# A hybrid encoder trunk: the recurrent mixer's triangular inverses turned by TensorE, masks applied when a product is read, and later adaLN loads and rows

## The edit

- In the recurrent mixer only the inverse `r_Z` is grown. Its transpose `r_X` is made at each level by TensorE (`tr`) and copied by ScalarE.
- The level's mask is put on the product when VectorE reads it from PSUM (`product`), and no longer on the matrix ahead of it (`ns` is gone). The masks are drawn for the turned position.
- The key and query products with the same left side are one product of 128 columns (`both`, `r_key_query`), which VectorE reads with two masks.
- The transpositions, bonus sums and products with the values, ahead of the levels before, stand between the products and the growth of a level (`beside`). The bonus sums use the banks of `psum_acc`.
- Four adaLN loads of layer 0 come three loads later; rows of the adaLN sums are turned into columns two steps after they are made, not one, and VectorE splits one more unit ahead of reading them; 26 products, not 20, are run for warming at the start.

```diff
+        r_N, r_Arb, r_X = (carve(18432 + 2048 * i, NE, CH) for i in range(3))
+        r_GH = arena[:, 18432:24576].rearrange("p (a e d) -> p e a d", a=3, e=NE)[:, :, 0:3:2, :]
+        r_F2 = carve(8192, KD, HD)
+        r_key_query = arena[:, 6144:14336].rearrange("p (a x) -> p a x", a=2)
...
-                    if l == 0 and i < 4:
-                        load_ada(0, 16 + i)
+                    if l == 0 and 3 <= i < 7:
+                        load_ada(0, 13 + i)
...
             def reduced_at(k, parts):
 
+                if k - 2 in parts:
+                    rows_as_columns()
                 if k in parts:
                     part_as_rows(*parts[k])
-                if k - 1 in parts:
-                    rows_as_columns()
...
-                    b = open_bank("dve")
-                    close_bank("dve", mm(b[:, :], halves[:, :], arena[:, 8192 + NB * j:8192 + NB * (j + 1)]))
+                    close_aux(mm(open_aux()[:, :], halves[:, :], arena[:, 8192 + NB * j:8192 + NB * (j + 1)]))
...
+                def both(pair, lh):
+
+                    n = jobs["aux"]
+                    pe.wait_ge(aux_free, n)
...
+                        k, tt = 4 * pair + e // 2, e % 2
+                        for q in range(2):
+                            b = psum_acc[(n + 2 * (e // 4) + q) % 4]
+                            for par in range(2):
+                                c = tokens(2 * tt + par)
+                                o = b[half(par), e % 4 * P:(e % 4 + 1) * P].rearrange("p (a d) -> p a d", a=2)
+                                last = mm(o, lh[half(q), k, c], r_key_query[half(q), :, k * S + c.start:k * S + c.stop])
+                            if e % 4 == 3:
+                                close_aux(last)
...
-                def product(pair, lv):
-                    pe.wait_ge(ns_ready, 2 * lv + pair + 1)
-                    read_out("dve", zj[pair])
-                    pj[pair] = crossed("act", pair, r_Ns, lambda pr, E: r_Z[pr, E, :])
-                    mark[("product", pair, lv)] = jobs["act"]
-
-                def grow(pair, lv):
-                    read_out("act", pj[pair])
-                    if pair in xj:
-                        pe.wait_ge(aux_free, xj[pair])
-                    zj[pair] = uncrossed("dve", pair, r_X, lambda pr, E: r_P[pr, E, :])
-                    if lv < 5:
-                        xj[pair] = each("aux", pair, r_P, lambda pr, E: r_X[pr, E, :])
...
-                def cross(pair):
-
-                    read_out("dve", zj[pair])
-                    b = open_aux()
-                    for e in range(8):
-                        E = 8 * (2 * pair + 1) + e
-                        for h in range(2):
-                            pr = half(h)
-                            last = mm(b[half(1 - h), e * CH:(e + 1) * CH], r_Z[pr, E, :], ident[pr, pr])
-                    return close_aux(last)
...
+                grown, N_read, P_read, X_read = {}, {}, {}, {}
+
+                def product(lv, pair):
+
+                    if lv == 1:
+                        read_out("act", N_read[pair])
+                        pe.wait_ge(inverse_ready, 2 * pair + 2)
+                    else:
+                        pe.wait_ge(aux_free, grown[pair])
+                    for h in range(2):
+                        b = open_bank("dve")
+                        for i in range(8):
+                            for odd in range(2):
+                                E = 16 * pair + 2 * i + odd
+                                last = mm(b[half(odd), i * CH:(i + 1) * CH], r_N[half(h), E, :], r_Z[half(h), E, :])
+                        P_read[pair] = close_bank("dve", last)
+                    for s in range(2):
+                        b = open_bank("act")
+                        for m in range(4):
+                            E = 8 * (2 * pair + s) + 2 * m
+                            last = tr(b[:, m * P:(m + 1) * P], r_Z[:, E:E + 2, :].rearrange("p e d -> p (e d)"))
+                        X_read[pair] = close_bank("act", last)
+
+                def grow(lv, pair):
+
+                    read_out("dve", P_read[pair])
+                    read_out("act", X_read[pair])
+                    for odd in range(2):
+                        b = open_aux()
+                        for i in range(8):
+                            for h in range(2):
+                                last = mm(b[half(h), i * CH:(i + 1) * CH], r_X[half(odd), 16 * pair + 2 * i + h, :],
+                                          r_P[half(odd), 16 * pair + 8 * h + i, :])
+                        grown[pair] = close_aux(last)
+
+                def beside(lv):
+
+                    if lv < 3:
+                        both(lv - 1, Ki)
+                    elif lv == 3:
+                        each("act", 0, r_before, value)
+                        each("act", 1, r_before, value)
+                    else:
+                        turned(r_k if lv == 4 else r_s)
+                        bonus(2 * lv - 8)
+                        bonus(2 * lv - 7)
                 pe.wait_ge(r_v2p, 2)
-                mark["N", 0] = gram("act", 0, KKd, Bi)
-                mk = [gram("aux", 0, Ki, KKd)]
-                mark["N", 1] = gram("act", 1, KKd, Bi)
-                mk.append(gram("aux", 1, Ki, KKd))
+                both(0, Bi)
+                N_read[0] = gram("act", 0, KKd, Bi)
                 turned(r_v)
-                flip(0)
+                both(1, Bi)
+                N_read[1] = gram("act", 1, KKd, Bi)
                 turned(r_xsA)
-                flip(1)
-                for pair in range(2):
-                    cross(pair)
-                    bonus(2 * pair)
-                    bonus(2 * pair + 1)
-                    pe.wait_ge(aux_free, mk[pair])
-                    each("act", pair, r_before, value)
-                for pair in range(2):
-                    gram("aux", pair, Bi, Rd)
-                for pair, src in ((0, r_k), (1, r_s)):
-                    turned(src)
-                    gram("aux", pair, Ki, Rd)
-                product(0, 1)
                 for lv in range(1, 6):
-                    if lv > 1:
-                        grow(1, lv - 1)
-                    product(1, lv)
-                    grow(0, lv)
-                    if lv < 5:
-                        product(0, lv + 1)
-                grow(1, 5)
+                    product(lv, 0)
+                    product(lv, 1)
+                    beside(lv)
+                    grow(lv, 0)
+                    grow(lv, 1)
...
-            keep_busy(20)
+            keep_busy(26)
...
-                    stream(first_unit("down2", l, 0) + k + UNITS)
+                    stream(first_unit("down2", l, 0) + k + 1 + UNITS)
...
+                def both(pair, near, near_mask, far):
+
+                    for i in range(2):
+                        for q in range(2):
+                            b = take_aux()[:, :].rearrange("p (e a d) -> p e a d", e=4, a=2)
+                            E = slice(8 * (2 * pair + q) + 4 * i, 8 * (2 * pair + q) + 4 * i + 4)
+                            tell(V.tensor_tensor(near[:, E, :], b[:, :, 0, :], every(near_mask, 4), ALU.mult))
+                            give_aux(V.tensor_tensor(far[:, E, :], b[:, :, 1, :], every(upto_c[:, :], 4), ALU.mult))
+
+                def first_inverses(pair):
+                    both(pair, r_Z, level[:, 0, :], r_Arb)
                     for u in (2 * pair, 2 * pair + 1):
+                        tell(V.tensor_tensor(unit(r_Z, u), unit(r_Z, u), every(eye_c[:, :]), ALU.add), inverse_ready)
+
+                def product(lv, pair):
+                    for h in range(2):
+                        b = take()
+                        give(V.tensor_tensor(unit(r_P, 2 * pair + h), blocks(b), every(level[:, lv, :]), ALU.mult))
+
+                def grow(pair):
+                    for odd in range(2):
                         b = take_aux()
-                        give_aux(V.tensor_tensor(unit(dst, u), blocks(b), every(m[:, :]), ALU.mult))
-
-                def ns(pair, lv):
-                    for s in range(2):
-                        u = 2 * pair + s
-                        tell(V.tensor_tensor(unit(r_Ns, u), unit(r_N, u), every(level[:, lv, :]), ALU.mult), ns_ready if s else dve_step)
...
+                        v = r_Z[:, 16 * pair + odd:16 * pair + 16:2, :]
+                        give_aux(V.tensor_tensor(v, v, blocks(b), ALU.add))
+
+                def beside(lv):
+
+                    if lv < 3:
+                        both(lv - 1, r_before, before_c[:, :], r_upto)
+                    elif lv > 3:
+                        bonus(2 * lv - 8)
+                        bonus(2 * lv - 7)
+                first_inverses(0)
+                first_inverses(1)
                 for lv in range(1, 6):
-                    for pair in range(2):
-                        if lv < 5:
-                            dve.wait_ge(act_full, mark[("product", pair, lv)])
```

(147 more changed lines are left out.)

1 line of the change is left out of this document (removed).

## The computation

```python
for i in range(DEPTH):                          # 4
    mod = (silu(c) @ ada_w[i] + ada_b[i])[:, None, :]
    sh1, sc1, gt1, sh2, sc2, gt2 = split(mod, 6)
    x = x + (1 + gt1) * mixer_i(rms_norm(x, norm1_w[i]) * (1 + sc1) + sh1)
    h = rms_norm(x, norm2_w[i]) * (1 + sc2) + sh2
    x = x + (1 + gt2) * (silu(h @ w1) * (h @ w3)) @ w2

# layer 1, the recurrent mixer: 16 heads of 64, a state of 64 x 64 per head
sa = einsum('bhij,bhj->bhi', state, -kk_t)
state = state * w_t + sa (x) bb_t + v_t (x) k_t
y_t = einsum('bhij,bhj->bhi', state, r_t)
```

## Baseline

| | us |
|---|---|
| median of three | 1776.16 |
| the profiled execution, its own time | 1787.37 |
| its span in the trace | 1785.6 |
| TensorE busy (matmul) | 1701.8 (95%) |
| VectorE busy | 1317.5 (74%) |
| ScalarE busy | 884.5 (50%) |
| read from HBM | 343.91 MB, 193 GB/s |

### Profiler output for the unedited kernel

How to read it: one execution, slowest core, us unless ns; L and a number is a source line. 1 busy time by engine, 2 the same in 40 slices (tenths; PEclk the granted TensorE clock), 3 DMA queues, 4 the chain that set the end, 5 groups by cost and what they waited for, 6 DMA issues and landing times.

```text
span 1785.6 us, 37847 instructions
## 1 busy us (share of the span) xinstructions
PE 1701.8 (95%) x16127; PEld 1595.9 (89%) x16127; DVE 1317.5 (74%) x1897; ACT 884.5 (50%) x1251; POOL 20.9 (1%) x62
## 2 busy tenths in 40 slices
PE   7999889999999987799999998999999999999998
PEld 6998789999987866689999997999999998999998
DVE  6897886899764857568897567599957977857553
ACT  3765764445423242344444565444445768645442
POOL 4000000000000000000000000000000000000000
PEclk8999999999999999999999998999999999999999
DMA  9563565899823400048998351399973632548651
GB/s 331 165 189 131 159 221 188 302 337 335 319 66 119 133 27 5 3 142 302 337 347 310 119 164 50 121 338 356 333 276 119 186 116 77 172 147 290 188 194 68
DMA packets 217801, 347.41 MB, mean 195 GB/s; under 512 B 8416, under 2 KB 175024, under 8 KB 217632
## 3 DMA queue, kind: packets, MB, share of 16 engines
q1 hardware_dynamic: 215856, 344.22, 56.9%
q10 hardware_dynamic: 1648, 0.43, 0.1%
q0 software_dynamic: 128, 0.33, 0.1%
HBM read 343.91 MB, written 1.05 MB: 193 GB/s over the span
## 4 chain that ended last, share of the span: by engine, by line
PE 65%; DVE 12%; DMA 12%; ACT 5%; issue 5%; ACTq 0%; DVEq 0%
PE psum_acc L441 24%; PE psum_dve L441 20%; PE psum_act L441 20%; DMA ring<-in_ffn_w_dram 11%; DVE w_lo L1322 4%; DVE arena L1293 2%; ACT w_hi L1851 2%; DVE arena L1433 1%; PE psum_act L444 1%; DVE arena L1597 1%; ACT g_hi L1890 1%; PE psum_dve L444 1%; DMA arena<-in_ada_b_dram 1%; DVE arena L1461 0%; DVE arena L1499 0%
## 5 line engine op out<-in xcount | busy, mean ns | idle before, releaser
L1322 DVE TENSOR_TENSOR w_lo<-ring,w_hi 128x1024 fp32r<-128x1024 f32 x432 | 518.1, 1222 | 192.6 <-ACT w_hi L1851 189.1
L1851 ACT ACTIVATE w_hi<-ring 128x1024 fp32r<-128x1024 f32 x432 | 458.4, 1061 | 386.7 <-DMA ring<-in_ffn_w_dram 242.8
L441 PE MATMUL psum_dve<-h_lo,w_hi 128*128 128x256 f32 x1216 | 332.3, 280 | 0.0
L441 PE MATMUL psum_act<-h_lo,w_hi 128*128 128x256 f32 x960 | 257.6, 280 | 0.0
L1293 DVE SCALAR_TENSOR_TENSOR arena<-ring,vcol,arena 128x512 f32<-128x512 f32 x336 | 239.1, 748 | 4.2 <-DMA ring<-in_ada_w_dram 0.7
L441 PEld LDWEIGHTS psum_dve<-h_lo,w_hi 128*128 128x128 f32 x1216 | 225.6, 188 | 0.1
L441 PE MATMUL psum_acc<-g_hi,w_hi 128*128 128x256 f32 x704 | 201.4, 286 | 0.4 <-DVE w_lo L1322 0.4
L441 PE MATMUL psum_dve<-h_hi_ffn,w_hi 128*128 128x256 f32 x704 | 196.1, 280 | 3.2 <-DVE w_lo L1322 3.2
L441 PE MATMUL psum_acc<-g_hi,w_lo 128*128 128x256 f32 x704 | 197.6, 281 | 0.0
L441 PE MATMUL psum_acc<-g_lo,w_hi 128*128 128x256 f32 x704 | 197.6, 281 | 0.0
L441 PE MATMUL psum_dve<-h_hi_ffn,w_lo 128*128 128x256 f32 x704 | 195.9, 280 | 0.0
(11 more groups left out here) (319 smaller groups left out, 3364.8 us busy)
## 6 DMA issues: line engine op xcount, KB each, us to landing
ring<-in_ffn_w_dram SPq DMA_DIRECT2D x132, 1024.0 KB, 7.3
ring<-in_ada_w_dram SPq DMA_DIRECT2D x96, 1024.0 KB, 7.2
ring<-in_m_in_w_dram SPq DMA_DIRECT2D x48, 1024.0 KB, 5.4
ring<-in_m_out_w_dram SPq DMA_DIRECT2D x16, 1024.0 KB, 4.9
ring<-in_r_w_rkv_dram SPq DMA_DIRECT2D x12, 1024.0 KB, 5.4
ring<-in_f_qkvf_w_dram SPq DMA_DIRECT2D x12, 1024.0 KB, 5.2
ring<-in_r_out_w_dram SPq DMA_DIRECT2D x4, 1024.0 KB, 5.0
ring<-in_f_out_w_dram SPq DMA_DIRECT2D x4, 1024.0 KB, 4.9
```

Of the source, the lines that this page charges most:

```text
L441: return nc.tensor.matmul(o, l, r, start=start, stop=stop, skip_group_check=True)
L1322: tell(V.tensor_tensor(o, raw, hi, ALU.subtract), split_ready, hold=False)
L1851: tell(A(o, raw, ACT.Copy), hi_ready)
```

## A guess before measuring

In the mixer, waits between levels of the inverse were taken as the bound, with TensorE neither full nor limited by transfers. 1776 less 9 (mixer), 4 (rows) and 1 (warming) gave 1762 us, range 1749 to 1777.

## On the chip

Run time went down by 1.1%.

The changed kernel takes 1758.17 us (median of four, 1755.03 to 1764.0) against 1776.56 us before: 18.4 us less, or 1.0% by these medians; the ratio on record is 0.9886 with a 95% interval of 0.9857 to 0.9914, or 1.1%. The profiled execution took 1764.0 us (span 1762.2), before 1787.37 (1785.6), so the two traces lie 23.4 us apart, 5 us more than the medians.

A forecast was written before the change was run, and what follows sets the result against it.

The forecast's parts named there:

- The class held likeliest: Whole kernel: a change within 1%, given chance 0.61, against 0.32 for faster and 0.07 for slower by over 1%.
- The mixer, forecast 88.9 to 80 us: Recurrent mixer's inverse and preparation: TensorE's work grows from some 66 to 74 us, waits shrink to 6; gain 9 us.
- The price of a block: Mixer's blocks of 32 products: 0.88 to 1.22 us through four quadrants, 1.67 using two at a time; eight transpositions 1.29.
- The row of 1.67: Profile reading from the mixer before, taken as the price in us of a block using two quadrants at a time.
- The five levels, put at 47 us: Mixer's inverse: per half of the heads product and growth 1.7 us each, eight transpositions 1.3; 4.7 together, 47 for five levels.
- the work beside them, put at 16: Mixer: TensorE's work that now stands beside the levels, about 16 us of the 74 counted.
- The way in which the time would have ended on the other side: Mixer's 20 product and growth blocks: same-row pairs not side by side, 1.7 us each, 34 more, about 1796; slower class 0.07.
- The adaLN loads, counted as nothing: Later adaLN loads of layer 0: counted as no change in time.
- The rows turned later, forecast 4 us: adaLN sums' columns turned two steps after their rows: most of TensorE's 4.8 us of waits should go, gain 4 us.
- The warming products, forecast 1 us: Start, 25 to 28 us: six more products may keep the clock up, but transfers fill the stretch; gain 1 us.

## Afterwards

### Why the prediction was right

The time was forecast at 1762 us in a range of 1749 to 1777, a gain of 14 us; it is 1758.17, a gain of 18.4. The class held likeliest, a change within 1%, was just missed: the kernel is 1.0% faster by the medians and 1.1% by the ratio. The main cause of the measured gain is the recurrent mixer: from its opening to the last growth of the inverse it took 88.86 us before and 79.75 after, 9.1 us less. The second is VectorE's order in the first output projection, 5.8 us. The mixer was forecast for the right reason. That the whole came out so near is in part luck: the loads and the start gave more than was counted, and a fall of the clock took some back.

- **The mixer, forecast 88.9 to 80 us.** Right, in size and in mechanism. TensorE's work was to rise from about 66 to 74 us and its waits to fall; by the trace it rose from 68.81 to 73.09, and the waits fell from 20.0 to 6.7. With the new mixer alone the stretch was 79.74 us and the kernel took 1774.1 us where the kernel before took 1782.49 (ratio 0.9962, 0.9935 to 0.9989). With the work that now stands beside the levels put ahead of them again, the stretch took 84.1 us. The levels alone then took 43.98, with TensorE busy throughout, against 52.64 before, while the opening and the work ahead came to 40.1 where the old preparation took 36.2. So the new form of the levels is worth 8.7 us in the levels, 3.9 of which are lost ahead of them, and doing the other work beside them is worth 4.4, of which 2.3 are two blocks that ran at the lower clock level.
- **Which part of the new form freed the levels is not settled.** It is hardly the mask passes that VectorE lost: thinned in the old kernel, in four of the five levels, they gave back 1.7 us of 88.9. What is left is the second growth that is gone, TensorE's transposition in its place, the new order of the two halves, and banks that are handed on one by one and not by twos. These were not tried apart.
- **The price of a block.** A block of 32 products that reads one half of the rows was put at 1.67 us and measured 1.84 for a product and 1.6 for a growth (two in 3.19 us); eight transpositions were put at 1.29 and took 1.02 in the levels. The row of 1.67 had 50 of a block's 64 instructions in it; the row of that trace with 63 has 1.85. The five levels, put at 47 us, took 43.98 with nothing beside them, and the work beside them, put at 16, kept TensorE busy for some 18 (73.09 less 43.98 and the opening's 10.82): the two misses nearly cancel. The way in which the time would have ended on the other side, that pairs of quadrants with the same rows don't run side by side and cost 34 us more, didn't come. Such a block took 1.84, as much as the 1.85 over two quadrants with different rows, and one that turns through all four took 1.00. The Trainium skill, "TensorEngine Tiling (Array Packing)", section "Tiling Modes", says that in 64x64 mode there are four tiles which work independently. The trace agrees, with these three times.
- **The adaLN loads, counted as nothing.** This is the step that failed. Four loads of adaLN weights come three places later, and no time was given to that. Put back alone, they brought the first output projection from 56.6 to 62.4 us; it took 62.4 to 63.1 in four traces with the early loads and 56.5 to 56.9 in three with the later ones. The kernel's gain fell from 18.4 to 12.0 us (ratio 0.9927 against 0.9886, in intervals that just overlap). The forecast weighed the transfers and not the engine that sums what they bring. With the early loads VectorE had sums to make between the low halves of the projection's first weights, and TensorE waited 4.7 us for these halves. In the changed kernel VectorE is busy for as long there (44.59 us against 44.89), but the sums come later, and TensorE doesn't wait. With the loads early and their sums thinned to a column the projection took 57.1 us.
- **The rows turned later, forecast 4 us.** Right for the waits: TensorE's 4.8 us on the copied rows are gone. For the whole time it isn't shown: with the old order of rows and splits put back the kernel lost 1.4 us by the medians and 2.8 by the ratios, in intervals that overlap widely. In the traces the down parts of three feed-forward networks give 189.2 to 192.6 us with the old order and 186.8 to 188.7 with the new.
- **The warming products, forecast 1 us.** Too small, as far as the traces go: the first weights are converted at 33.4 to 34.8 us in five traces with 26 products, at 37.3 to 37.6 in three with 20. The forecast held that the transfers fill that stretch; they do, with a share of 1.03 at either clock, but the first norm's sums ran at the lower clock level, and ScalarE waited 6.39 us for them before and 2.27 after. The first norm came 5.2 us sooner (31.4 us, before 36.6) and the first weights 3.6: ScalarE now waits 1.72 us there for the weights' transfer, so that much of the argument held. Four of the five still lead by some 3 us where the output projection begins (237.9 to 238.3 us against 241.2 to 242.7), the fifth no longer (241.5). What reaches the end wasn't timed by itself.
- **Why 18.4 and not more.** 9.1, 5.8, 1 to 3 for the rows and some 3 at the start make 19 to 21. The traces show one thing that takes some back: from the last growth to the mixer's last norm five traces took 80.1 to 81.2 us and three, all with the new mixer, 84.5 to 85.8, among them the changed kernel's own. In these TensorE's clock falls to the lower level once more. In the changed kernel this comes behind 20 us in which TensorE was busy for 16.1; in the kernel before it was busy for 16.2 there, and the clock held behind them. The two traces with the old mixer don't have this fall, of the six with the new one three; whether the shorter stretch makes it likelier is open. The 4.2 us by which the first feed-forward network's up part differs between the two traces are not shown to be the change's: with the parts ahead of it as before, it took 135.4, 138.8 and 141.0 us.

The windows in which the clock falls in the changed kernel, and the same place before:

```profile
741.60:746.60 5.00, 5.00 (x16) 2.25 (x16) 4.76 (x9) 0.63 (x1) 0.00 (x0) 0.92 0.01 3
746.60:751.60 5.00, 5.00 (x21) 4.35 (x22) 4.76 (x9) 1.26 (x2) 0.00 (x0) 0.50 0.53 174
```

```profile
765.00:770.00 5.00, 5.00 (x18) 2.36 (x16) 4.75 (x9) 0.63 (x1) 0.00 (x0) 1.00 0.02 3
770.00:775.00 5.00, 5.00 (x42) 4.78 (x41) 4.76 (x9) 1.52 (x3) 0.00 (x0) 1.00 0.71 235
```

In the second window of the first fence 21 instructions of TensorE ran in 5 us, where 42 did before.

### What to carry to other kernels

Where an engine that should be the limit is busy for only some 70% of a stretch, more work for it can shorten the stretch, if that work replaces a longer way through other engines: here 4.3 us more on TensorE took out 13 us of its waits. A transfer costs the engine that must read it as well as the queue that brings it; before moving one, see what else that engine has to hand over in the same windows. And a mask pass that fills an engine isn't the limit until thinning it has shortened the stretch.

### What the runs showed of the hardware that I had not expected

Eight fp32 transpositions of 128x128 take 1.29 us where TensorE comes to them out of a wait and 1.02 where it comes straight from a block of 64x64 products, so it seems that some of their time lies under the block before them. And executions of kernels that are the same there differ by up to 6 us in one feed-forward part in which the transfers are nearly full (135.1 to 141.0 over eight traces; DMA share 0.89 and 0.92 in the two main ones), as much as the second largest cause in this study; only the same stretch in several traces tells such a difference from an effect.
